# One of two row tiles scaled on VectorE instead of ScalarE at each RMS norm

## What was changed

`xs_ready`, which counted both row tiles, becomes two semaphores, one for each row tile. ScalarE scales row tile 0 alone; VectorE scales row tile 1 in a new function `norm_scale(n)`, which stands ahead of `norm_low(n)` at all four norms. At norms 0 and 1 VectorE's split of the next weight tile (`low_l(0)`, `low_l(MIX)`) stands behind `norm_scale`. Squares, root, transposes and `norm_low` keep their engines.

```diff
--- before.py
+++ after.py
@@ -281,7 +281,8 @@
         tile_used = sem("tile_used")
         mtile_in = [sem(f"mtile_in{s}") for s in range(RM)]
         mtile_used = sem("mtile_used")
-        ss_ready, rstd_ready, xs_ready = sem("ss_ready"), sem("rstd_ready"), sem("xs_ready")
+        ss_ready, rstd_ready, xs0_ready, xs1_ready = (
+            sem("ss_ready"), sem("rstd_ready"), sem("xs0_ready"), sem("xs1_ready"))
         nT_ps, xnT_ready = sem("nT_ps"), sem("xnT_ready")
         proj_ready, u_ready = sem("proj_ready"), sem("u_ready")
         u_out, u_in = sem("u_out"), sem("u_in")
@@ -695,8 +696,7 @@
                     s.activation(xs[:, t, :], h[:, t, :], ACT.Square, accum_out=st[:, t:t + 1]).then_inc(ss_ready, 1)
                 act.wait_ge(rstd_ready, n + 1)
                 act.wait_ge(par_in, 16)
-                for t in range(NT):
-                    s.activation(xs[:, t, :], h[:, t, :], ACT.Copy, scale=st[:, 2 + t:3 + t]).then_inc(xs_ready, 1)
+                s.activation(xs[:, 0, :], h[:, 0, :], ACT.Copy, scale=st[:, 2:3]).then_inc(xs0_ready, 1)
                 if n == 0:
                     high_l(0)
                 for kc in range(KC):
@@ -944,6 +944,11 @@
                     v.tensor_tensor(llo[k % RL][:, part], ringA[k % RA][:, part], lhi[k % RL][:, part].bitcast(F32),
                                     ALU.subtract).then_inc(llo_ready, 1)
 
+            def norm_scale(n):
+
+                dve.wait_ge(rstd_ready, n + 1)
+                v.tensor_scalar(xs[:, 1, :], h[:, 1, :], st[:, 3:4], None, ALU.mult).then_inc(xs1_ready, 1)
+
             def norm_low(n):
 
                 for kc in range(KC):
@@ -954,6 +959,7 @@
                                            R(n // 2, "g1" if n % 2 == 0 else "g2")[:, kc:kc + 1],
                                            xnh[:, kc, :].bitcast(F32), ALU.mult, ALU.subtract).then_inc(xnl_ready, 1)
 
+            norm_scale(0)
             dve.wait_ge(par_in, 16)
             low_l(0)
             norm_low(0)
@@ -1162,6 +1168,7 @@
                         hn = h[:, t, n * BLK:(n + 1) * BLK]
                         v.tensor_tensor(hn, hn, PB[4 + 2 * n + t], ALU.add).then_inc(h1_ready, 1)
                 if l == 0:
+                    norm_scale(1)
                     low_l(MIX)
                     norm_low(1)
                     low_l(MIX + 1)
@@ -1213,6 +1220,7 @@
                         for n in range(2):
                             hn = h[:, t, n * BLK:(n + 1) * BLK]
                             v.tensor_tensor(hn, hn, PB[4 + 2 * n + t], ALU.add).then_inc(h2_ready, 1)
+                    norm_scale(2)
                     norm_low(2)
                     low_l(BASE[1] + 1)
 
@@ -1242,6 +1250,7 @@
             v.tensor_tensor(rtl, wr, rth.bitcast(F32), ALU.subtract).then_inc(rt_parts, 1)
             v.tensor_copy(tri_r, C("tri")).then_inc(rt_parts, 1)
             v.tensor_copy(ones_r, C("ones")).then_inc(rt_parts, 1)
+            norm_scale(3)
             norm_low(3)
             v.memset(PH[:, :, NE, :], 0.0).then_inc(first_y, 1)
             no_result_yet()
@@ -1390,7 +1399,7 @@
                     for c in range(2):
                         for t in range(NT):
                             if q == 0 and c == 0:
-                                pe.wait_ge(xs_ready, NT * n + t + 1)
+                                pe.wait_ge(xs1_ready if t else xs0_ready, n + 1)
                             kc = 2 * q + c
                             last = tr(PB[q][:, 256 * c + 128 * t:256 * c + 128 * t + 128],
                                       xs[:, t, kc * P:(kc + 1) * P], ident)
```

## The computation

```python
def rms_norm(x, g):
    y = x * rsqrt(mean(x * x, axis=-1, keepdims=True) + EPS)
    return y * g

for layer in range(2):
    xn = rms_norm(h, norm1_g[layer])
    proj = xn @ w_in[layer]                   # 1024 x 3328 columns
    ...                                       # attention, retention, diagonal SSM
    h = h + mixed @ w_out[layer]
    xn2 = rms_norm(h, norm2_g[layer])
    if layer == 0:
        h = h + (silu(xn2 @ w_gate) * (xn2 @ w_up)) @ w_down   # dense, width 2816
    else:
        h = h + top-2-of-8 experts, each such a SwiGLU of width 3584, gated by softmax(xn2 @ router)
```

## Baseline

| what | us |
|---|---|
| time, median of 3 (lowest to highest) | 1561.65 (1558.97 to 1562.33) |
| span of the profiled execution | 1561.2 |
| TensorE busy | 1464.8 (94%) |
| VectorE busy | 1195.9 (77%) |
| ScalarE busy | 960.6 (62%) |

### Profiler output for the unedited kernel

The page is one execution under the profiler, slowest core; times in us unless marked ns, Lnnn a source line. Parts: engine busy times, 40 slices in busy tenths (PEclk is TensorE's granted clock), DMA queues, the critical chain, the costliest instruction groups (busy, mean ns, idle before and its releaser), DMA issues.

```text
span 1561.2 us, 20265 instructions
## 1 busy us (share of the span) xinstructions
PE 1464.8 (94%) x7367; PEld 1228.3 (79%) x7367; DVE 1195.9 (77%) x1068; ACT 960.6 (62%) x855; POOL 174.5 (11%) x231
## 2 busy tenths in 40 slices
PE   6879879998998799999999999999999999999996
PEld 6667879997786688788878878878877887887885
DVE  5685585445475888888888888879888888888885
ACT  5433524444453577777677777776777767676773
POOL 3911994000300000000000000000000000000000
PEclk9979999999999899999999999999999999999999
DMA  7343435554533599899989989989989998999990
GB/s 265 115 123 93 146 128 185 188 188 135 164 121 139 209 362 348 308 373 356 354 318 355 366 309 363 354 305 373 349 309 374 354 371 312 350 365 327 359 365 33
DMA packets 194860, 425.93 MB, mean 273 GB/s; under 512 B 9504, under 2 KB 32512, under 8 KB 194656
## 3 DMA queue, kind: packets, MB, share of 16 engines
q1 hardware_dynamic: 193120, 422.36, 75.6%
q0 software_dynamic: 1696, 3.02, 1.1%
HBM read 422.07 MB, written 2.10 MB: 272 GB/s over the span
## 4 chain that ended last, share of the span: by engine, by line
PE 85%; DVE 5%; POOL 3%; ACT 3%; issue 2%; DMA 1%; SPq 0%; ACTq 0%; DVEq 0%; POOLq 0%
PE psum L1406 25%; PE psum L1408 25%; PE psum L1407 25%; PE psum L1677 2%; PE psum L1683 2%; PE psum L1719 2%; DVE llo L944 1%; DVE wlo L1229 1%; ACT whi L867 1%; DMA par<-in_params 1%; PE psum L1395 1%; PE psum L1513 1%; PE psum L1512 1%; ACT L867 0%; ACT xs L699 0%
## 5 line engine op out<-in xcount | busy, mean ns | idle before, releaser
L1229 DVE TENSOR_TENSOR wlo<-ringM,whi 128x2048 fp32r<-128x2048 f32 x240 | 547.4, 2292 | 90.5 <-ACT whi L867 90.5
L867 ACT ACTIVATE whi<-ringM 128x2048 fp32r<-128x2048 f32 x240 | 458.4, 1916 | 94.3 <-PE psum L1408 94.2
L1406 PE MATMUL psum<-whi,xgh 128*128 128x512 f32 x896 | 354.6, 396 | 5.9 <-DVE wlo L1229 5.4
L1408 PE MATMUL psum<-whi,xgl 128*128 128x512 f32 x896 | 349.5, 390 | 0.0
L1407 PE MATMUL psum<-wlo,xgh 128*128 128x512 f32 x896 | 348.8, 389 | 0.0
L944 DVE TENSOR_TENSOR llo<-ringA,lhi 128x1024 fp32r<-128x1024 f32 x122 | 167.6, 1416 | 128.8 <-ACT lhi L720 128.5
L1229 DVE TENSOR_TENSOR wlo<-ringA,whi 128x2048 fp32r<-128x2048 f32 x96 | 218.9, 2292 | 25.5 <-ACT whi L867 24.8
L720 ACT ACTIVATE lhi<-ringA 128x1024 fp32r<-128x1024 f32 x122 | 122.5, 1054 | 166.8 <-PE psum L1408 163.2
L1406 PEld LDWEIGHTS psum<-whi,xgh 128*128 128x128 f32 x896 | 168.2, 188 | 43.1 <-DVE wlo L1229 8.3
L1408 PEld LDWEIGHTS psum<-whi,xgl 128*128 128x128 f32 x896 | 168.2, 188 | 36.1
L867 ACT ACTIVATE whi<-ringA 128x2048 fp32r<-128x2048 f32 x96 | 184.3, 1920 | 18.4 <-PE psum L1408 18.1
(11 more groups left out here) (303 smaller groups left out, 1827.0 us busy)
## 6 DMA issues: line engine op xcount, KB each, us to landing
ringM<-in_moe_w_up SPq DMA_DIRECT2D x96, 1024.0 KB, 7.3
ringM<-in_moe_w_down SPq DMA_DIRECT2D x80, 1024.0 KB, 7.2
ringM<-in_moe_w_gate SPq DMA_DIRECT2D x64, 1024.0 KB, 7.2
ringA<-in_moe_w_gate SPq DMA_DIRECT2D x48, 1024.0 KB, 7.2
ringA<-in_moe_w_down SPq DMA_DIRECT2D x32, 1024.0 KB, 6.7
ringA<-in_w_in SPq DMA_DIRECT2D x20, 1024.0 KB, 5.2
ringA<-in_moe_w_up SPq DMA_DIRECT2D x16, 1024.0 KB, 6.2
ringA<-in_ffn_w_gate SPq DMA_DIRECT2D x11, 1024.0 KB, 5.4
```

The source lines that it names most:

```text
L867: s.activation(whi[:, mt % RS, :], ringM[mt % RM], ACT.Copy).then_inc(whi_ready, 1)
L1229: v.tensor_tensor(wlo[:, mt % RS, :], ringM[mt % RM], whi[:, mt % RS, :].bitcast(F32), ALU.subtract).then_inc(wlo_ready, 1)
L1406: m(o, ah, bh, start=start, stop=False, skip_group_check=True)
L1408: return m(o, al, bh, start=False, stop=stop, skip_group_check=True)
```

## On the chip

The edit hardly moved the run time (-0.31%).

The changed kernel took 1556.7 us (median of 6, 1555.54 to 1557.88) where the kernel before took 1561.97 us beside it (median of 6, 1558.97 to 1563.77): ratio 0.9969, 95% interval 0.9957 to 0.998. The two intervals overlap; the change is worth 0.2 to 0.3%, some 3 to 5 us. (The input projection in the reference above has 2560 columns, not 3328.)

What follows compares the result with a forecast made beforehand. The prediction took the kernel to be bound by TensorE. Norms 1 to 3 gave 3 times 1.04, or 3.1 us, norm 0 nothing; after half-clock losses 2.3 us remained, giving 1559.4 us, 8 times in 10 between 1557.4 and 1562.0.

Steps and rivals of the forecast that it cites:

- the moved subtraction: Norm 1: the first feed-forward tile's split moves from 155.94 to about 160.4, ends near 162.7, early enough for xnl.
- within 0.2%: Whole kernel: time within 0.2% of the kernel before, chance 0.68; faster by over 0.2% had 0.27, slower 0.05.
- norm 0 is worth nothing: Norm 0: earlier transposes gain nothing, as the chain goes through the parameter load ending at 16.1 us and GpSimd's work.
- The sum: Norms 1, 2 and 3: transposes start earlier, 3 times 1.04 is 3.1 us; with some lost, 2.3 us in all.
- TensorE's half clock: After the gap at norms: if full clock returns no earlier than before, each gained microsecond yields half.
- The ring load: Behind norm 1's split: next load goes out about 4.4 us later; no wait expected, TensorE having over 10 us of work.
- The rival: Norm 1: VectorE's scaling waits behind GpSimd's power, xnl 2.3 us late, ring load costs 4.4 us; about 1566 us, slower 0.05.

## Afterwards

### Why the prediction was right in its direction and too small in its size

**Main cause.** TensorE waits less for the norms. With the two row tiles scaled at the same time, the 16 transposes of a norm take 3.7 us from the first to the last instead of 4.5 us, and the first product behind them starts 0.8 us earlier. At norm 0 VectorE's next subtraction also comes earlier and frees GpSimd 1.0 us earlier, and at norm 1 the moved subtraction lets GpSimd's root end 0.85 us earlier. TensorE's idle time up to the output store fell from 91.3 to 88.3 us for the same 7367 matmuls (87.2 us in a second profile of the change). So the traces put the change at some 3 us. The rest of the difference between the two profiles is TensorE's busy time, which goes with the granted clock. It fell from 1464.8 to 1461.6 us, but it was 1460.0 us in a kernel with serial scaling and only the subtraction moved, so it is not shown to come from the change.

**The time and the range.** Forecast was 1559.4 us, a gain of 2.3 us, in a range of 1557.4 to 1562.0 us. Measured were 1556.7 us, below that range, and 1558.47 us in a second session. The most likely outcome was given as "within 0.2%"; the ratio was 0.9969 and then 0.9982, a gain at or over 0.2%.

**The step that failed: norm 0 is worth nothing.** The sum gave norm 0 no term, and the runs put it at about 1.0 us. It was argued from the chain of waits, which passes from the parameter load to GpSimd's work on the diagonal SSM and so past norm 0. The chain is right, but GpSimd's work is not independent of norm 0. VectorE subtracts for two weight tiles right behind the norm, and the GpSimd operation that met the second of these subtractions ended only with it. With the parallel scaling undone at norm 0 alone, that subtraction ended at 18.71 us instead of 17.94 us, GpSimd's operation took 2.11 us instead of 1.14 us, the squares of norm 1 came 1.0 us later, and the kernel took 1559.73 us against 1558.47 us for the change beside it. The intervals of the two ratios overlap, so the 1.0 us rests on the traces: GpSimd's first store behind norm 0 goes out 25.8 to 26.0 us after the last sum of squares in five profiles with the parallel scaling, and 26.8 us after it in two without. When ScalarE scaled four times more at norm 0, for 4.7 us, the kernel became 2.5 to 4.5 us slower.

**The size at norms 1 to 3.** The sum took 1.04 us per norm, the distance between the starts of the first transpose and the other 15. The measured shortening is 0.8 us, as the first transpose (0.23 us when it stands in the group of 16) used to be done inside that gap. About 0.8 us of the 3.1 us was then to be lost to TensorE's half clock. At norm 2 the whole lead was lost to it: TensorE's full clock, at which matmuls of 256 columns start every 0.12 us and not every 0.21 us, came back 5.2 us after the first transpose with the change (366.00 to about 371.2), and 4.3 us after it before (370.25 to about 374.6). The first product started 0.82 us earlier, counted from the last sum of squares, the twentieth 0.03 us later, and both kernels reached the same matmul 48.0 us behind the norm. At norm 3 nothing was lost: the first product started 0.82 us and the twentieth 0.95 us earlier. So the forecast was right that the half clock can take a gain back, but how much it takes differs from norm to norm. In the second profile of the change the twentieth product was 0.28 us later at norm 2 and 0.80 us earlier at norm 3.

**Norms 2 and 3 in the whole.** Norm 2 to norm 3 took 131.26 and 131.29 us in the two kernels with serial scaling and 129.78 to 130.48 us in six with the parallel one. In the changed kernel this 1.2 us is not the lead carried on: 0.3 us is idle time and 0.9 us busy time, gained where the granted clock was 0.89 instead of 0.77, 48 to 63 us behind the norm (1.00 in the second profile of the change). The stretch was shorter in all six, and why the clock is higher isn't shown. From norm 3 to the issue of the output store it is 1057.2 us in both serial kernels, 1056.2 to 1056.6 us in five of the others and 1057.0 us in a sixth; this gain is idle time (0.66 of 0.79 us). With four more scalings at norm 2, for 4.7 us, the stretch to norm 3 was 5.2 to 5.4 us longer, so norm 2 is on the path.

**Norm 1 brought nothing by its scaling.** The forecast counted a full microsecond there. The first product of TensorE did start earlier, by 0.8 us from the scaling and 0.9 us from the moved subtraction (next point), and VectorE's first product with the gate came 1.2 to 1.4 us sooner. But 40 to 80 us later VectorE's subtractions and GpSimd's preparation of layer 1 hold each other up (four subtractions took 18.8 us with the change and 18.1 us before, where they take 1.18 us each alone). In the forty microseconds from 48 us behind the norm TensorE's granted clock was 0.83 instead of 0.91, it did 168 matmuls instead of 187, and the lead was gone. From norm 1 to norm 2 the changed kernel took 212.33 and 211.39 us, the kernel before 210.64 us: 1.1 us less idle time in the first of them, and 2.8 us more busy time. That the scaling at norm 1 is itself the cause of the loss was not settled: without it the kernel measured 0.9989 of the time before, with an interval of 0.997 to 1.0008.

**The moved subtraction was taken for harmless, and it helps at its place.** Ahead of the norm it ran into GpSimd's first operation of the root, which took 1.04 us in the kernel before; moved behind the root alone, that operation took 0.19 us and norm 1 to norm 2 fell from 210.64 to 209.72 us. With the subtraction put back ahead, all else as in the change, it took 1.05 us. The ring load behind it went out at 155.59, 4.5 us behind the last sum of squares instead of 1.5 us; that is 3.0 us later, where 4.4 us was forecast, and no wait for it was seen before the stretch described above.

**The rival did not come.** The slower outcome had VectorE's scaling wait behind GpSimd's 2.89 us power at norm 1. The power began at 152.31 us, VectorE's scaling at 152.36 us, and the scaling took 0.75 us as at the three other norms; VectorE's subtraction right behind it took 2.36 us, as elsewhere. The Trainium skill, page "SBUF — State Buffer", section "SBUF: two separate sides", says that the port pair that VectorE and GpSimd share is an "exclusive lock": the instruction that starts first has it to its end, and the other one waits. By that rule the scaling and the subtraction would have waited for the power; this trace shows no such wait, while the GpSimd operations that were held until the subtraction ended (1.04, 1.05 and 2.11 us) are in keeping with it. So is a later power, which began 0.04 us behind a subtraction (159.13 and 159.09 us) and took 3.97 us, against 2.93 us in the kernel with only the subtraction moved, where it began first. VectorE's scaling was put at 1.2 us, from the time of its subtractions, and took 0.75 us. The Trainium skill, page "VectorE: DVE Perf Modes", section "The perf-mode tier table", puts tensor_scalar on float32 in SBUF at twice the rate of tensor_tensor; 0.75 against 1.18 us goes that way. It changed nothing here, since ScalarE's 1.15 us ends later.

**What stays open.** Two measurements of the change gave 5.3 and 3.0 us, and the traces account for 3.0 us of idle time. A single profile's idle time is not exact either: it was 92.1 us in the kernel that was serial at norm 1 alone, whose profile was of a longer execution (1564.6 us). What the two profiles differ by beyond the idle time goes with the clock. The same program up to norm 1 took 150.73 us from norm 0 in one execution and 145.53 us in another, with TensorE busy 126.6 us at a granted clock of 0.90 and 121.8 us at 0.93; most of the 5.9 us between the two profiles in the first stretch is this. Whole executions differ in the same way: of 63 executions of the kernel before, the 9 with a granted clock of 0.975 took 1558.9 to 1560.3 us and the 24 with 0.972 or 0.973 took 1561.9 to 1566.7 us. The change had 0.973 or less in 3 of 16, too few to say that it makes the longer ones rarer. The output store took 5.0 and 5.1 us in the two kernels with serial scaling throughout and 5.6 to 6.5 us in the others, which no run here explains.

### What to carry to other kernels

A chain of waits that runs past a piece of work doesn't make that work free: look at what the engines do right behind it, and whom that meets. Where VectorE subtracts or multiplies two SBUF tensors of 1024 elements or more while GpSimd is on the path, keep the VectorE operation out of the moment when GpSimd is released; moving one subtraction took GpSimd's operation from 1.04 to 0.19 us, at no cost that these runs show. A gain of a microsecond in a kernel whose single executions differ by 5 us is read from several profiles cut at the same points, and not from the difference of two spans; splitting each stretch into TensorE's busy and idle time keeps the clock apart from the waits. And an earlier start in front of TensorE's half clock need not arrive: look at the twentieth matmul, and not at the first.

### What the runs showed of the hardware

In each of these cases a small GpSimd operation that began during VectorE's subtractions (two SBUF inputs) ended within 0.07 us of their end: in the kernel before at 158.34 against 158.29, with the split ahead again at 154.78 against 154.73, with serial scaling at norm 0 at 18.78 against 18.71, and in the change at 18.01 against 17.94. Alone such operations take 0.19 to 0.29 us. GpSimd's power of 128x16 elements behind the root took 2.89 us at norm 1 both with VectorE beside it and without (kernel before), and held up neither VectorE's scaling (0.75 us) nor its subtractions (2.36 us for two). A power that began 0.04 us behind a subtraction took 3.97 us. Not every operation is held to the end of both subtractions: one that began at 223.31 in the change took 1.19 us, and the second of the two subtractions beside it ended at 225.57. So the one that starts second was held when it was GpSimd's, and was not seen held when it was VectorE's beside a power; beside GpSimd's products of 128x2048 and 128x2304 elements VectorE's subtractions were held (18.8 us for four).

TensorE's busy time for the same 676 matmuls was 126.64 us at a granted clock of 0.90 and 121.66 us at 0.93.
